# Attention: five projection units of each head move from the head ahead of it to its own first steps

## The chip, the cores and the metric

The kernel runs on all 8 cores of one Trainium2 chip; every core does the same program on its share of the data. The metric is the device time in microseconds (us) of the slowest core, as the median of several runs. PE is the matmul engine (TensorE), DVE the vector engine, ACT the scalar engine, POOL GpSimd, SP the sync engine, which issues transfers.

## What is computed

One layer with an attention branch and a retention branch on the same modulated input. The change is in the attention branch alone, of which this is the core (per head: 128 columns each of q, k, v and z; the latent tokens' q and k are rotated, and the cached keys and values come first):

```python
h = (_layernorm(x, MOD_EPS) * (1.0 + scale) + shift).astype(x.dtype)
proj = h @ p['w_in']
...
qa = _apply_rope(qa, cos, sin)
ka_rot = _apply_rope(ka, cos, sin)
k_all = jnp.concatenate([ctx_k, ka_rot], axis=1)
...
s = jnp.einsum('bqhmd,bkhmd->bmhqk', q, k) * scale
p = jax.nn.softmax(s, axis=-1)
w = p[:, 0] - lam * p[:, 1]
o = jnp.einsum('bhqk,bkhd->bqhd', w, v)
...
oa = oa * lax.rsqrt(jnp.mean(jnp.square(oa), axis=-1, keepdims=True) + LN_EPS)
oa = (oa.reshape(b, n, E_A).astype(x.dtype) * jax.nn.silu(za)) @ p['w_pa']
```

## The kernel before, in words

A core has 20 tiles of 128 tokens: 4 of context (column block 0 of 512 tokens) and 16 latent ones (blocks 1 to 4; queries and gates only for blocks 1 and 2). Nothing here is scheduled by a compiler: each engine's instructions stand in the order in which the code writes them, and semaphores join the engines.

**The start** (`pe_start`, `act_start`, `dve_start`, `pool_start`) takes the tiles in ten pairs, p = 0 to 9. DVE takes statistics (L578, L582), POOL makes the root in four small operations (`root`, L456 to L462), ACT normalizes the tile in place (L502), PE transposes the pair into PSUM in four quarters (`turn`, L539), and ACT (L512, six blocks) and DVE (L608, two blocks) move it out as columns of hT. In each pass p the statistics, roots and normalizations written are those of pair p + 2; each stands behind the eviction of pair p on DVE and ACT.

**A projection unit** (kind, a) is one 128x512 block of head h's q, k, v or z for token block a. It is made in 8 parts (`unit_part`): one 128x512 matmul a part (L768), or for v four of 128x128 (L765), into one of PSUM's banks 6 and 7, used in turn. `unit_read` takes it out on DVE: q and k of block 0 are copied (kind "k" twice), v is copied, z waits for ACT's tanh (`silu_tanh`, L868) before L982. The kinds "qr" and "kr" are rotated: DVE shuffles (L990) and multiplies (L991), then POOL multiplies and adds (`rope`, L1072 and L1078). The next unit in a bank waits for the read of the last one. There are 16 units a head. Those of head 0 are made in the start, behind pairs 2 to 9 (`FIRST_UNITS`, `units_behind`); those of head h + 1 stand between the attention steps of head h (`HEAD_UNITS`), and head 7's steps hold four gate units in their place (`gate_part`, L782, whose weights use the same two buffers WA).

**The attention** has 38 steps a head in six groups of 256 queries (`GROUP_STEPS` 1, 1, 9, 9, 9, 9). A step is 4 score matmuls two steps ahead (L806), one exponential of 128x1024 on ACT (L879), 8 product matmuls (L827), and then whatever `plan_attention` has put behind it. The plan spreads the parts evenly over the head's steps; a group's last step counts double. Behind a group's last products DVE reads them out (`fin`, L1013 to L1024), POOL makes the root (L1100, L1102), DVE scales (`on`, L1049), PE transposes back (`turn` in `pe_attn`, L837, written at the middle of a unit) and DVE multiplies by the gate (L1055). The next group's first products wait for `fin`. After head 7 all engines meet (`meet`), and the retention stage begins at L1191 with weights WR.

POOL also issues the loads of weights. At the first step of head h it waits for that head's last unit and then loads the weights of head h + 2, or in heads 6 and 7 the gate's, in head 7 also two of WR (L1063).

## Time and profile before

| what | value |
|---|---|
| median of 3 runs | 1160.53 us (1160.53 to 1161.56) |
| the profiled execution's own time | 1160.23 us |
| span of its slowest core (core 2) | 1159.2 us; the eight cores 1147.4 to 1159.2 us |
| PE, DVE, ACT, POOL busy | 84%, 47%, 50%, 33% |
| first exponential of head 0, of head 7, first matmul of the next stage | 123.4, 599.3, 661.1 us |
| chain that ended last | PE 65%, issue 10%, DVE 9%, DMA 7%, ACT 5%, POOL 4% |

Head 3 runs from 397.3 to 464.6 us (first exponential to first exponential), head 7 from 599.3 to 651.9 us. All times in the views are of core 2 and count from its first instruction. PEclk is the granted TensorE clock as a share of 2.4 GHz. In a timeline, instructions of one line that follow each other are merged into one row, with their count; the bracket gives the idle time of the engine before the row and what released it. PE's ends are modelled: the distance from a row to the next is the better duration.

### The profile page before, as it was taken

The numbers are of one execution on the slowest core, as the hardware profiler recorded it, in microseconds if no ns is written. First come the engines' busy times: TensorE is split into PE (matmuls) and PEld (weight loads), VectorE is DVE, ScalarE is ACT, GpSimd is POOL, SyncE is SP. The second block draws the span as 40 slices with busy tenths as digits, with TensorE's granted clock in tenths as the row PEclk, the third lists the DMA queues.
The fourth block names the chain that finished last, engine by engine and source line by source line (L and its number), as shares of the span: only waits on it lengthen the run. The fifth ranks groups of instructions, "written<-read, shape, count | busy, mean of one in ns | idle before, by whom it ended". The sixth has DMA issues, their size and how long they took to land.

```text
span 1159.2 us, 26358 instructions; the slowest of 8 cores (1147.4 to 1159.2 us)
## 1 busy us (share of the span) xinstructions
PE 976.3 (84%) x9189; PEld 625.3 (54%) x9296; DVE 550.1 (47%) x1481; ACT 575.4 (50%) x838; POOL 386.8 (33%) x552
## 2 busy tenths in 40 slices
PE   1276888998999999999988699999997298999993
PEld 1255555564655656465555487777775143444441
DVE  1366655537454453745542245555555111223766
ACT  1366566755655665565657446666666111111222
POOL 2235531505133150513320112222222377323556
PEclk9999999999999999999999899999999598999997
DMA  9993501102020110202015022222200757747953
GB/s 175 220 253 61 110 20 19 21 20 38 19 38 20 15 25 20 38 21 38 19 20 74 2 23 34 35 34 32 36 13 6 155 120 143 109 73 123 177 155 145
DMA packets 58032, 78.24 MB, mean 67 GB/s; under 512 B 5552, under 2 KB 48304, under 8 KB 57648
## 3 DMA queue, kind: packets, MB, share of 16 engines
q0 software_dynamic: 42640, 38.80, 25.0%
q1 hardware_dynamic: 13392, 37.30, 9.6%
q8 instruction: 79, 1.29, 0.5%
q10 hardware_dynamic: 1872, 0.44, 0.3%
q14 instruction: 49, 0.40, 0.1%
HBM read 103.80 MB, written 11.53 MB: 99 GB/s over the span
## 4 chain that ended last, share of the span: by engine, by line
PE 65%; issue 10%; DVE 9%; DMA 7%; ACT 5%; POOL 4%; DVEq 0%; SPq 0%; ACTq 0%; POOLq 0%
PE PS L1498 14%; PE PS L827 11%; PE PS L768 9%; PE PS L1191 9%; PE PS L806 6%; PE PS L765 5%; DMA s_WG<-wg 3%; DMA s_wm<-w_mod 3%; PE PS L1483 3%; PE PS L1196 2%; ACT s_E L879 2%; DMA s_XT<-xs 2%; DVE s_oa L1020 1%; ACT s_onr L1303 1%; PE PS L837 1%
## 5 line engine op out<-in xcount | busy, mean ns | idle before, releaser
L879 ACT ACTIVATE s_E<-PS 128x1024 bf16<-128x1024 f32 x304 | 308.8, 1024 | 177.6 <-PE PS L806 175.1
L827 PE MATMUL PS<-s_vS,s_E 128*128 128x129 bf16 x2176 | 168.6, 220 | 13.2 <-ACT s_E L879 7.1
L827 PEld LDWEIGHTS PS<-s_vS,s_E 128*128 128x128 bf16 x2176 | 140.9, 98 | 61.0 <-issue 25.9
L768 PE MATMUL PS<-s_hTa,s_WA 128*128 128x512 bf16 x529 | 146.6, 384 | 14.0 <-DVE s_tza L982 5.0
L1100 POOL TENSOR_TENSOR s_ss<-s_ss,s_eps 128x2 f32<-128x2 f32 x48 | 9.5, 198 | 319.7 <-DVE s_o L1024 319.7
L1498 PE MATMUL PS<-s_hTa,s_WG 128*128 128x512 bf16 x375 | 91.2, 395 | 20.5 <-DMA s_WG<-wg 19.7
L806 PE MATMUL PS<-s_qT,s_kT 64*128 64x256 bf16 x1088 | 106.8, 275 | 0.0
L1191 PE MATMUL PS<-s_WR,s_hTa 128*128 128x256 bf16 x768 | 89.9, 273 | 0.0
L768 PEld LDWEIGHTS PS<-s_hTa,s_WA 128*128 128x128 bf16 x576 | 44.9, 98 | 69.3 <-issue 42.1
L1191 PEld LDWEIGHTS PS<-s_WR,s_hTa 128*128 128x128 bf16 x768 | 73.8, 98 | 7.8
L1072 POOL TENSOR_TENSOR s_rs<-s_rs,s_ropeS 128x512 f32<-128x512 f32 x48 | 61.0, 1270 | 49.0 <-DVE s_rs L990 48.8
L1498 PEld LDWEIGHTS PS<-s_hTa,s_WG 128*128 128x128 bf16 x384 | 38.7, 101 | 69.7 <-issue 28.2
L1520 ACT ACTIVATE s_ta<-PS,s_bgTh 128x512 f32<-128x512 f32 x24 | 16.5, 687 | 107.2 <-PE PS L1498 107.2
L1559 DVE SCALAR_TENSOR_TENSOR s_ta<-s_ta,PS 128x512 f32<-128x512 f32 x24 | 16.5, 688 | 108.8 <-PE PS L1498 108.3
L1616 POOL TENSOR_TENSOR s_mT<-s_ta,s_tr 128x512 bf16<-128x512 f32 x24 | 30.2, 1260 | 90.6 <-DVE s_tr L1563 90.5
L765 PE MATMUL PS<-s_WA,s_hTa 128*128 128x128 bf16 x768 | 53.0, 220 | 3.5 <-DVE s_r L991 3.5
L539 PE MATMUL PS<-s_ident,s_XT 128*128 128x128 f32 x160 | 26.3, 331 | 32.7 <-ACT s_XT L502 31.0
L765 PEld LDWEIGHTS PS<-s_WA,s_hTa 128*128 128x128 bf16 x768 | 43.7, 98 | 15.0 <-issue 14.2
L1278 ACT ACTIVATE s_vr<-PS 128x256 bf16<-128x256 f32 x80 | 30.6, 382 | 41.1 <-DVE s_kd L1337 41.1
L1191 PE MATMUL PS<-s_WR,s_hTb 128*128 128x192 bf16 x512 | 48.1, 253 | 1.2 <-DVEq L375 1.2
L1055 DVE SCALAR_TENSOR_TENSOR s_oagT<-PS,s_gsc,s_tza 128x256 bf16<-128x256 f32 x48 | 23.1, 482 | 51.3 <-PE PS L837 51.3
L1514 ACT ACTIVATE s_Z<-s_Z,s_nbb,s_rsb 128x1024 f32<-128x1024 f32 x12 | 14.9, 1241 | 64.1 <-POOL s_nbb L1596 64.1
(183 smaller groups left out, 1757.9 us busy)
## 6 DMA issues: line engine op xcount, KB each, us to landing
s_WG<-wg POOLq DMA_DIRECT2D x16, 1024.0 KB, 11.3
s_XT<-xs SPq DMA_DIRECT2D x20, 512.0 KB, 11.8
s_WA<-wa POOLq DMA_DIRECT2D x8, 1024.0 KB, 10.1
s_WR<-wr POOLq DMA_DIRECT2D x8, 768.0 KB, 10.3
s_X<-xs SPq DMA_DIRECT2D x12, 512.0 KB, 7.3
y<-s_Z SPq DMA_DIRECT2D x12, 512.0 KB, 2.6
s_wm<-w_mod POOLq DMA_DIRECT2D x4, 1024.0 KB, 29.5
s_Z<-w_out SPq DMA_DIRECT2D x8, 512.0 KB, 10.4
```

The lines of the kernel that those rows point to most:

```text
L539: ins = pe.transpose(t.PS[:, pair_bank(p, k), c0:c0 + 128], t.XT[g % NX][:, kt * 128:(kt + 1) * 128], t.ident)
L765: ins = pe.matmul(PS[:, b, t4 * 128:(t4 + 1) * 128], lhsT=hcols(t, kt, tt * 128, 128), rhs=W[:, kt, c0:c0 + 128], start=(kt == 0), stop=(k ...
L768: ins = pe.matmul(PS[:, b, :], lhsT=W[:, x, c0:c0 + 128], rhs=hcols(t, x, a * 512, 512), start=(x == 0), stop=(x == 7))
L806: ins = pe.matmul(PS[:, (gs % 2) * 2 + m, j * 256:(j + 1) * 256], lhsT=kap[64 * m:64 * m + 64, :], rhs=t.qT[i][64 * m:64 * m + 64, q0:q0 + ...
L827: ins = pe.matmul(PS[:, 4 + qt, m * 256:m * 256 + 129], lhsT=E[:, m, j, qt * 128:(qt + 1) * 128], rhs=vap, start=(kp == 0 and j == 0 and m ...
L879: act.activation(out=t.E[gs % 3], in_=PS[:, b:b + 2, :].rearrange("p m (j q) -> p m j q", j=2), func=AF.Exp, scale=0.125).then_inc(s.ex, 1)
L1072: pool.tensor_tensor(out=t.rs[ri % 2], in0=t.rs[ri % 2], in1=t.ropeS[:, (a - 1) * 512:a * 512], op=ALU.mult).then_inc(s.rope_m, 1)
L1191: ins = pe.matmul(PS[:, b, t2 * 256:t2 * 256 + 256 - c0], lhsT=hcols(t, kt, tt * 128, 128), rhs=t.WR[i][:, kt, c0:256], start=(kt == 0), s ...
L1278: act.activation(out=t.vr[i][:, a * 2:a * 2 + 2, :], in_=pv[:, :, v0:v0 + 128], func=AF.Copy).then_inc(s.b_act, 1)
L1483: ins = pe.matmul(PS[:, tile_bank(tt) + hf, :], lhsT=t.mT[:, kt, tt * 128:(tt + 1) * 128], rhs=W[:, kt, hf * 512:(hf + 1) * 512], start=(k ...
L1498: ins = pe.matmul(PS[:, u % NB4, :], lhsT=W[:, kt, q * 128:(q + 1) * 128], rhs=src[:, kt, tg * 512:(tg + 1) * 512], start=(kt == 0), stop= ...
L1616: pool.tensor_tensor(out=t.mT[:, j, tg * 512:(tg + 1) * 512], in0=t.ta[n % 2], in1=t.tr[n % 2], op=ALU.add).then_inc(s.g_m, 1)
```

## The change

The sixteen units are split. Eleven (`EARLY_UNITS`) are still made a head ahead; five (`LATE_UNITS`: the last keys and values of block 4, the second and third gate block, the second query block) are made between the first steps of their own head. So the start makes 11 units, heads 0 to 6 hold 5 + 11, and head 7 holds 5 and the 4 of the gate. The scores of a head's third group now wait for four ropes instead of six, and there are new waits on single ropes and values at later steps. PE waits at the end of the start for the last pair's eviction, since the late units read it. The loads of weights move from a head's first step to the first step of its fifth group.

```diff
@@ pe_start
+    pe.wait_ge(s.hT_a, len(ACT_BLOCKS) * 10)
+    pe.wait_ge(s.hT_d, len(DVE_BLOCKS) * 10)
@@
-HEAD_UNITS = (("kr", 1), ("qr", 1), ("kr", 2), ("kr", 3), ("kr", 4), ("qr", 2), ("q", 0), ("k", 0), ("v", 0),
-              ("z", 0), ("v", 1), ("v", 2), ("v", 3), ("v", 4), ("z", 1), ("z", 2))
-FIRST_UNITS = ((("q", 0), ("k", 0), ("v", 0), ("z", 0)), (("kr", 1), ("qr", 1), ("v", 1), ("z", 1)),
-               (("kr", 2), ("qr", 2), ("v", 2), ("z", 2)), (("kr", 3), ("v", 3)), (("kr", 4), ("v", 4)))
+EARLY_UNITS = (("kr", 1), ("qr", 1), ("kr", 2), ("kr", 3), ("q", 0), ("k", 0), ("v", 0), ("z", 0), ("v", 1), ("v", 2), ("v", 3))
+LATE_UNITS = (("kr", 4), ("v", 4), ("z", 1), ("qr", 2), ("z", 2))
+FIRST_UNITS = ((("q", 0), ("k", 0), ("v", 0), ("z", 0)), (("kr", 1), ("qr", 1), ("v", 1)), (("kr", 2), ("v", 2)),
+               (("kr", 3), ("v", 3)), ())
@@ plan_attention
-        todo = parts if h < 7 else gates
+        units = [(h, kind, a) for kind, a in LATE_UNITS] + ([(h + 1, kind, a) for kind, a in EARLY_UNITS] if h < 7 else gates)
+        todo = [unit + (x,) for unit in units for x in range(PARTS)]
@@ scores
         if g == 2 and kp == 0:
-            pe.wait_ge(s.rope_add, 6 * (h + 1))
+            pe.wait_ge(s.rope_add, 6 * h + 4)
...
+        if g == 2 and kp == 7:
+            pe.wait_ge(s.rope_add, rope_count(h, "kr", 4))
+        if g == 4 and kp == 0:
+            pe.wait_ge(s.rope_add, rope_count(h, "qr", 2))
@@ products
         if g == 2 and kp == 1:
+            pe.wait_ge(s.u_dve, U2[h, "v", 3] + 1)
+        if g == 2 and kp == 7:
             pe.wait_ge(s.u_dve, U2[h, "v", 4] + 1)
@@ pool_attn
-        if g == 0:
-            pool.wait_ge(s.u_pe, U2[(h,) + HEAD_UNITS[-1]] + 1 if h else U2[(0,) + FIRST_UNITS[-1][-1]] + 1)
+        if g == 4 and kp == 0:
+            pool.wait_ge(s.u_pe, U2[(h,) + LATE_UNITS[-1]] + 1)
```

The places that matter, as the built programs have them (line numbers behind 564 are 2 to 9 higher in the changed kernel).

On DVE in the start, behind pair 5 (the last blocks moved ahead of here were pair 5's, the hTb row is pair 6's): before,

```order
L978 CAST s_vS_64_106<-PS 128x4x128
L982 SCALAR_TENSOR_TENSOR s_tza_55_97<-s_tmpz_71_113,PS 128x512
L608 TENSOR_SCALAR s_hTb_44<-PS,s_scale1T_62,s_shiftT_61 128x256 x2
L578 BN_STATS s_st_46_88<-s_XT_92_134 128x6 x2
L582 BN_AGGR s_mv_89<-s_st_46_88 128x2
L578 BN_STATS s_st_46_88<-s_XT_93_135 128x6 x2
L582 BN_AGGR s_mv_89<-s_st_46_88 128x2
L990 STREAM_SHUFFLE s_rs_68_110<-PS 128x512
```

and now

```order
L987 CAST s_vS_64_106<-PS 128x4x128
L610 TENSOR_SCALAR s_hTb_44<-PS,s_scale1T_62,s_shiftT_61 128x256 x2
L580 BN_STATS s_st_46_88<-s_XT_92_134 128x6 x2
L584 BN_AGGR s_mv_89<-s_st_46_88 128x2
L580 BN_STATS s_st_46_88<-s_XT_93_135 128x6 x2
L584 BN_AGGR s_mv_89<-s_st_46_88 128x2
L999 STREAM_SHUFFLE s_rs_68_110<-PS 128x512
L1000 TENSOR_TENSOR s_r_0_66_108<-PS,s_ropeC_99 128x512
```

The read of the gate unit z 1 (L982), which waits for ACT's tanh, no longer stands between the copy of v 1 and pair 6's eviction and pair 8's statistics. Behind pair 7 the read of z 2 is gone in the same way, and of the two ropes behind pair 6 (L990, L991) one is left.

On PE, from the last pair's transposes into attention (L765 and L768 are units, then L768 and L771; L806, then L813, are scores): before,

```order
L765 MATMUL PS<-s_WA_59_101,s_hTb_44 128x128 [waits hT_a,hT_d,u_dve]
L765 MATMUL PS<-s_WA_59_101,s_hTb_44 128x128 x31
L768 MATMUL PS<-s_hTb_44,s_WA_59_101 128x512 [waits hT_a,hT_d,u_dve]
L768 MATMUL PS<-s_hTb_44,s_WA_59_101 128x512 x7
L765 MATMUL PS<-s_WA_59_101,s_hTb_44 128x128 [waits hT_a,hT_d,u_dve]
L765 MATMUL PS<-s_WA_59_101,s_hTb_44 128x128 x31
L806 MATMUL PS<-s_qT_60_102,s_kT_62_104 128x256 [waits idb,memset,u_dve]
L806 MATMUL PS<-s_qT_60_102,s_kT_62_104 128x256 x7
L827 MATMUL PS<-s_vS_64_106,s_E_80_122 128x129 [waits u_dve,ex]
```

and now

```order
L768 MATMUL PS<-s_WA_59_101,s_hTb_44 128x128 [waits hT_a,hT_d,u_dve]
L768 MATMUL PS<-s_WA_59_101,s_hTb_44 128x128 x31
L813 MATMUL PS<-s_qT_60_102,s_kT_62_104 128x256 [waits hT_a,hT_d,idb,memset,u_dve]
L813 MATMUL PS<-s_qT_60_102,s_kT_62_104 128x256 x7
L836 MATMUL PS<-s_vS_64_106,s_E_80_122 128x129 [waits u_dve,ex]
```

One unit is left of the three, and the first scores have the wait for the whole of hT.

On PE at the end of head 7 (L782, then L785, is the gate; L837, then L846, the turns back; L1191, then L1200, the next stage): before,

```order
L827 MATMUL PS<-s_vS_65_107,s_E_82_124 128x129 x8
L782 MATMUL PS<-s_WA_52_94,s_silB_85 128x512
L827 MATMUL PS<-s_vS_65_107,s_E_80_122 128x129 x8
L782 MATMUL PS<-s_WA_52_94,s_silB_85 128x512
L837 MATMUL PS<-s_identb_49,s_on_89_131 128x128 x2
L837 MATMUL PS<-s_identb_49,s_on_90_132 128x128 x2
L837 MATMUL PS<-s_identb_49,s_on_91_133 128x128 x2
L1191 MATMUL PS<-s_WR_104_146,s_hTb_44 128x192 x64
```

and now

```order
L785 MATMUL PS<-s_WA_52_94,s_silB_85 128x512 x2
L836 MATMUL PS<-s_vS_65_107,s_E_82_124 128x129 x8
L785 MATMUL PS<-s_WA_52_94,s_silB_85 128x512
L836 MATMUL PS<-s_vS_65_107,s_E_80_122 128x129 x8
L785 MATMUL PS<-s_WA_52_94,s_silB_85 128x512 x3
L846 MATMUL PS<-s_identb_49,s_on_91_133 128x128 x2
L1200 MATMUL PS<-s_WR_104_146,s_hTb_44 128x192 x64
```

With nine units in head 7 instead of four there are nine places for a turn, and one is left for the end instead of three.

## Rows read from the trace of the kernel before

**Rows 1.** Stretches: us; busy PE, PEld, DVE, ACT, POOL (x); PEclk; DMA share; GB/s.
```profile
599.30:651.90 52.60, 42.32 (x479) 25.80 (x487) 18.31 (x75) 38.22 (x40) 8.07 (x15) 0.97 0.38 52
397.30:464.60 67.30, 62.89 (x708) 39.41 (x716) 34.14 (x102) 40.01 (x42) 21.49 (x25) 1.00 0.13 25
```

**Rows 2.** Timeline of PE, 56 to 136 us: start, duration, group, [idle before <-releaser].
```profile
89.75 1.91 PE L539 MATMUL PS<-s_ident,s_XT 128*128 128x128 f32 x16
...
97.63 1.89 PE L768 MATMUL PS<-s_hTa,s_WA 128*128 128x512 bf16 x8 [3.67 <-DVE s_tza L982]
...
113.20 3.40 PE L539 MATMUL PS<-s_ident,s_XT 128*128 128x128 f32 x16 [2.44 <-ACT s_XT L502]
116.44 1.95 PE L765 MATMUL PS<-s_WA,s_hTb 128*128 128x128 bf16 x32
...
122.87 0.61 PE L806 MATMUL PS<-s_qT,s_kT 64*128 64x256 bf16 x8
```

**Rows 3.** Timeline of ACT, 60 to 126 us.
```profile
86.65 1.24 ACT L502 ACTIVATE s_XT<-s_XT,s_nbl,s_rsl 128x1024 f32<-128x1024 f32 x1 [0.32 <-POOL s_nbl L462]
...
96.12 0.57 ACT L868 ACTIVATE s_tmpz<-PS 128x512 f32<-128x512 f32 x1
96.60 2.83 ACT L512 ACTIVATE s_hTb<-PS,s_shiftT,s_scale1T 128x256 bf16<-128x256 f32 x6
...
113.34 5.57 ACT L512 ACTIVATE s_hTb<-PS,s_shiftT,s_scale1T 128x256 bf16<-128x256 f32 x12
```

**Rows 4.** Timeline of DVE, 60 to 126 us.
```profile
88.14 1.28 DVE L578 BATCH_NORM_STATS2 s_st<-s_XT 128x6 f32<-128x512 f32 x2
...
91.27 0.67 DVE L978 CAST s_vS<-PS 128x512 bf16<-128x512 f32 x1
96.80 0.69 DVE L982 SCALAR_TENSOR_TENSOR s_tza<-s_tmpz,PS 128x512 bf16<-128x512 f32 x1 [4.86 <-ACT s_tmpz L868]
97.41 0.99 DVE L608 TENSOR_SCALAR s_hTb<-PS,s_scale1T,s_shiftT 128x256 bf16<-128x256 f32 x2
```

**Rows 5.** Timeline of POOL, 60 to 130 us.
```profile
89.17 1.27 POOL L1072 TENSOR_TENSOR s_rs<-s_rs,s_ropeS 128x512 f32<-128x512 f32 x1
...
91.81 0.19 POOL L456 TENSOR_TENSOR s_rsl<-s_mv,s_epsm 128x1 f32<-128x1 f32 x1
...
93.33 0.19 POOL L456 TENSOR_TENSOR s_rsl<-s_mv,s_epsm 128x1 f32<-128x1 f32 x1
...
95.13 0.96 POOL L429 DMA_DIRECT2D s_WA<-wa  x1 [0.25 <-issue]
```

**Rows 6.** Timeline of PE, 540 to 640 us: products that begin steps, and a boundary's wait.
```profile
550.64 0.62 PE L827 MATMUL PS<-s_vS,s_E 128*128 128x129 bf16 x8
...
551.96 0.62 PE L827 MATMUL PS<-s_vS,s_E 128*128 128x129 bf16 x8
...
599.60 0.61 PE L827 MATMUL PS<-s_vS,s_E 128*128 128x129 bf16 x8 [0.28 <-ACT s_E L879]
...
632.18 0.61 PE L827 MATMUL PS<-s_cvb,s_E 128*128 128x129 bf16 x8 [1.03 <-DVE s_oa L1020]
```

**Rows 7.** Timeline of PE, 640 to 680 us: last steps, turns, the next stage.
```profile
641.29 0.61 PE L827 MATMUL PS<-s_vS,s_E 128*128 128x129 bf16 x8
...
643.95 0.61 PE L827 MATMUL PS<-s_cvb,s_E 128*128 128x129 bf16 x8 [1.72 <-DVE s_oa L1020]
...
659.59 0.37 PE L837 MATMUL PS<-s_identb,s_on 128*128 128x128 bf16 x2 [0.86 <-DVE s_oagT L1055]
661.12 7.68 PE L1191 MATMUL PS<-s_WR,s_hTb 128*128 128x192 bf16 x64 [1.16 <-DVEq L375]
```

**Rows 8.** Timeline of all engines, 640 to 664 us: the last normalization on DVE.
```profile
657.33 0.48 DVE L1049 TENSOR_SCALAR s_on<-s_oa,s_ss 128x128 bf16<-128x128 f32 x2 [0.75 <-POOL s_ss L1102]
```

**Rows 9.** DMA issues of the whole span: tile, engine, count, KB, median us to landing.
```profile
s_WA<-w_mod POOLq DMA_DIRECT2D x2, 1024.0 KB, 8.7
```

**Rows 10.** Timeline of all engines, 135 to 160 us: PE waits longest for a rope's read.
```profile
154.97 0.27 PE L837 MATMUL PS<-s_identb,s_on 128*128 128x128 bf16 x2 [2.40 <-DVE s_r L991]
```

More of the change, by code:

```diff
@@ L660, in plan_attention @@
     later, turns = [], []
-    parts = [(kind, a, x) for kind, a in HEAD_UNITS for x in range(PARTS)]
-    gates = [("g", n, x) for n in range(4) for x in range(PARTS)]
+    gates = [(8, "g", n) for n in range(4)]
     weight = sum(g - 1 + LAST_WEIGHT for g in GROUP_STEPS)
@@ L690, in plan_attention @@
                 while emitted < len(todo) and emitted * weight < done * len(todo):
-                    kind, a, x = todo[emitted]
-                    key = ("g", a) if kind == "g" else (h + 1, kind, a)
+                    uh, kind, a, x = todo[emitted]
+                    key = ("g", a) if kind == "g" else (uh, kind, a)
                     if x == 0:
@@ L696, in plan_attention @@
                         turn(post)
-                    post.append(("u", h + 1, kind, a, x))
+                    post.append(("u", uh, kind, a, x))
                     if x == PARTS - 1:
@@ L700, in plan_attention @@
                         if kind == "z":
-                            later.append((gs + 1, ("zz", h + 1, a)))
+                            later.append((gs + 1, ("zz", uh, a)))
                     emitted += 1
@@ L717, in rope_count @@
 def rope_count(h, kind, a):
-    units = HEAD_UNITS if h else [u for group in FIRST_UNITS for u in group]
-    order = [u for u in units if u[0] in ("qr", "kr")]
+    units = (EARLY_UNITS if h else [u for group in FIRST_UNITS for u in group])
+    order = [u for u in tuple(units) + LATE_UNITS if u[0] in ("qr", "kr")]
     return 6 * h + order.index((kind, a)) + 1
@@ L758, in unit_part @@
             pe.wait_ge(s.u_dve, PLAN2.free[h, kind, a])
-        if (kind, a) == (HEAD_UNITS[0] if h else FIRST_UNITS[0][0]):
+        if (kind, a) == (EARLY_UNITS[0] if h else FIRST_UNITS[0][0]):
             pe.wait_ge((s.wa_ld0, s.wa_ld1)[i], 16 * (h // 2 + 1))
@@ L962, in unit_read @@
     dve.wait_ge(s.u_pe, n + 1)
-    if h >= 2 and (kind, a) == HEAD_UNITS[0]:
+    if h >= 2 and (kind, a) == EARLY_UNITS[0]:
         dve.wait_ge(s.av, STEPS * (h - 1))
```

## The prediction

> **What bounds the kernel now.** I read the busy time by stretch first, then the timelines of the start engine by engine, then those of PE in the last head and at its end. Heads 0 to 6 are PE's: in head 3 PE is busy 62.9 of 67.3 us, ACT 40.0 [rows 1]. Head 7 is not: with 32 parts in place of 128 it lasts 52.6 us, with PE busy 42.3, and a short step takes (641.29 - 632.18) / 8 = 1.14 us [rows 6, 7], little over ACT's exponential. So a part costs PE (62.89 - 42.32) / 96 = 0.21 us of busy time, and in head 7 some of that is free.
>
> The start is nobody's. PE sits idle 3.67 us ahead of one unit, because DVE has not read a bank [rows 2]; DVE sat idle 4.86 us ahead of that read, because the tanh was not there [rows 4]; ACT had the tanh written behind the two normalizations of pair 7 [rows 3]; those waited for POOL's roots, which stood behind two ropes of 2.65 us (89.17 to 91.81 is one [rows 5]); and DVE's next statistics stood behind its read. The circle turns once in two pairs. The units' places in the queues set this pace, more than PE's work.
>
> **The change, part by part. Start.** I follow the queues from 88 us, with these durations: a pair's transposes 1.9, a unit 1.7 (v 1.95) [rows 2], a normalization 1.24, six evictions 2.8 [rows 3], two statistics 3.1 (88.14 to 91.27), DVE's evictions 0.9, a v read 0.6, a rope's read 1.3 [rows 4], a root 1.5, a rope on POOL 2.65 [rows 5].
> - Pair 6: its transposes follow v 1 and the normalization that ends at 87.9; they need two banks that ACT frees from 87.8 on, and end at 90.2. kr 2 follows, to 92.3. DVE reads v 1 to 91.9 and, with no tanh to wait for, evicts at once; statistics of pair 8 to 96.0 (before, that began at 97.41 [rows 4]). kr 2's read ends at 97.3.
> - POOL is unchanged up to 96.1, the end of the issue at 95.13 [rows 5]. Roots of pair 8 to 99.2, one rope to 101.9 in place of two, roots of pair 9 to 105.0.
> - ACT is unchanged up to the tanh at 96.12. Evictions of pair 6 to 98.9, normalizations of pair 8 to 101.3, evictions of pair 7 to 104.1, normalizations of pair 9 to 106.6. Evictions of pair 8 to 109.4 and of pair 9 to 112.2.
> - PE: transposes of pair 7 at 96.3 to 98.6, v 2 to 100.6, pair 8 to 103.7, kr 3 to 106.0, pair 9 at 106.6 to 109.0, v 3 to 110.9. The new wait for hT then holds the first scores to about 112.3.
>
> First scores at 112.3 in place of 122.87 are 10.5 us. I take **-10.0**: half a us for transposes at half clock. The tiles of pairs 8 and 9 are wanted 5 us earlier than before or more; nothing in the rows of DVE here waits for a load, so I cost that at nothing; a late tile would push everything by what it is late. The bounds: no more than 10.8; at least 3.9, if pair 9's transposes stay at 113.20 and only the two units behind v 3 go, since ACT's last eviction ends at 113.34 + 5.57 = 118.9 [rows 3] and the scores would start at 119.0.
>
> **Heads 0 to 6** keep 16 units and the same numbers of parts at the same steps; only kinds change places. kr 4 stands where the next head's kr 1 did, v 4 where qr 1 did. One wait goes: each boundary costs 0.28 us on PE for an exponential that z 1's tanh had pushed back [rows 6], and no z stands there now. z 1 now ends in the middle of a nine-step group, where z 0 stood before and in head 6 no wait of PE on ACT is seen. 7 x 0.28 = **-2.0**. As no row shows the new mix, bounds of -2.0 and +2.0. The new waits on ropes and values I cost at nothing: kr 4's last part stands six steps ahead of the scores that need it (2 x 1.32 us and more a step, see below, over 8 us), against a read of 1.3, a rope of 2.65 and one more rope ahead of it, 6.6 us. If that cover goes, it is the rival below.
>
> **Head 7** gets 40 parts more, 72 for 38 steps. In a nine-step group the eight short steps get 13 parts instead of 6: five steps of two, three of one. A step of two takes 551.96 - 550.64 = 1.32 us [rows 6], one of one 1.14. So a group's short steps take 5 x 1.32 + 3 x 1.14 and 0.2 for a turn, 10.2 in place of 9.1: 4 x 1.1 = 4.5. The last steps cost nothing more: there PE waits 1.03 to 1.72 us for DVE's read of the sums [rows 6, 7], which covers two parts more (0.44). z 1 and z 2 put two tanhs of 0.6 on ACT, which paces here: 0 to 1.2, I take 0.5. And head 7's granted clock of 0.97 [rows 1] means some 3.2 us at the lower level, up to 1.6 us lost; PE has more to do now, I take half of it back, 0.8. Sum **+4.2**. The bounds: +2.7, if PE's idle time falls to the 4.4 us of head 3 (42.3 + 8.6 + 4.4 = 55.3), and +8.6, if all 40 parts are paid in full.
>
> The weight loads in head 7 come later. The gate's second half is now issued some 4 us after the last products of the fourth group start (2.66 for DVE's part, up to 1.5 for POOL's), and lands 8.7 us later [rows 9], 12.7 us in all; it is wanted after that last step (2.66, 641.29 to 643.95 [rows 7]), eight short steps (10.2) and another last one, over 15 us. The two WR loads right behind it have some 24 us to the next stage. Nothing, unless the three share the engines badly; other heads have a whole head's length of slack. On POOL only the roots of `fin` stand behind the moved wait, and the last late unit has ended by then.
>
> **The end.** Three turns followed head 7's last products; the last starts at 659.59 and the next stage at 661.12 [rows 7]. With one turn, it starts behind the normalization alone (657.33 + 0.48 [rows 8]), at about 658.1: **-1.5**. Bounds -2.5 and 0.
>
> **Sum:** -10.0 - 2.0 + 4.2 - 1.5 = -9.3. The profiled execution took 1160.23 us, so 1150.9; the median of the runs shown is 0.3 above it: **1151.2 us**.
>
> **Weighed against the skill.** Ahead of pair 9's transposes PE had been idle 2.44 us, and they took 3.40 us in place of 1.91 [rows 2]: the lower clock of 1.2 GHz. The Trainium skill (TensorE: Matmul & The Clock Gate, HAM oscillation) says that PE falls to half clock after gaps in its work and pays again to come back; that speaks against taking five units out of the start. By that rule alone the result would be that of the clock rival below; by the rows, which show the slow set once on this core, it is my -10.0.
>
> **The rivals.**
> - **Clock.** The gaps in the start stay and PE has less to fill them, so pair 9's transposes (+1.5) and v 3 (+1.9, as 1.95 doubles) run at 1.2 GHz right where nothing hides them. For it: the row at 113.20. Against it: ACT, not PE, ends my chain. -9.3 + 3.4 gives 1154.6. 0.12.
> - **The start keeps its pace**: ACT, DVE and POOL still pass 20 tiles in turn, something I have left out ties them, and only the units at the end count. -3.9 - 2.0 + 4.2 - 1.5 = -3.2: 1157.3. 0.12.
> - **Head 7 pays in full**: +8.6. For it: the full heads pay nearly so. Against: PE idles 10.3 of 52.6 us there [rows 1]. -4.9: 1155.6. 0.08.
> - **Slower: kr 4 comes late.** Keys, PE to DVE to POOL to PE, had a head's length before and have six steps now. If POOL or DVE is behind (decays on DVE, ropes in a row), the scores of the third group's eighth step stand, and with them the exponentials. The longest wait for a rope's read in the trace is 2.40 us [rows 10]; at that price in each of 8 heads it is +19.2, -9.3 + 19.2 = +9.9: 1170.4. It decides from 9.3 / 8 = 1.2 us a head. Against it: the margin above. 0.06.
> - **Nothing is left**: the retention stage waits for WR, or the later stages' loads take it all back: 1160.5. Against: those loads are issued by the same queues and shift along. 0.04.
> - That the change doesn't do what it says is excluded by the order of the instructions.
>
> **How the numbers follow.** 0.58 for the forecast. The range: all good bounds give 1147.7; upward it has to reach the clock, the full price and the unchanged pace. 1147.5 to 1158.0 leaves out the two last cases and some of the edges. A measurement of this kernel tells 0.2% (2.3 us) from no change. Faster by more: 0.58 + 0.12 + 0.07 of the full price + 0.09 of the unchanged pace, 0.86. Within 0.2%: 0.04 + 0.03 + 0.01, 0.08. Slower: 0.06.
>
> **What the new profile would show.** The first exponential near 113 instead of 123.4 and no wait of DVE for a tanh behind pairs 5 and 7; heads 1 to 6 at 67.0 to 67.4 us; head 7 at 55 to 58; the next stage 7.7 us behind the last exponential's start in place of 9.2 (651.9 to 661.1). I am wrong if the first exponential is past 117, if PE waits for a rope at the eighth step of each third group, or if head 7 reaches 61.

## The result and the profile after

The changed kernel takes **1155.57 us** (median of 6 runs, 1154.75 to 1158.57) where the kernel before, on the same chip, takes 1160.35 (median of 6, 1159.19 to 1161.56): a ratio of 0.9963, 95% interval 0.9950 to 0.9976. It is faster by 4.8 us; the forecast was 9.3 us. 1155.57 lies inside the range that was given. Executions in which a die ran at a lower clock are left out of every time and ratio here, and where the profiled execution was one of them, the rows come from a core of the other die.

Cut at the same places on all eight cores, medians of the cores in us (end: from the last exponential's start to the next stage's first matmul):

```
                                     before   after   change   forecast
pair 4's transposes -> first exp.     47.8    38.2     -9.6     -10.0
heads 0 to 6                         477.4   479.4     +2.0      -2.0
head 7                                52.0    56.3     +4.3      +4.2
end                                    9.3     7.7     -1.6      -1.5
sum                                                    -4.9      -9.3
```

Three terms of the sum came out within 0.4 us; heads 0 to 6 missed by 4. Head 0 was 3.4 us shorter and heads 1 to 6 together 4.8 us longer (medians again; on core 2 2.7 shorter and 5.3 longer), so the miss lies in heads 1 to 6 and is larger than the line shows. That the sum of -4.9 meets the measured -4.8 is partly luck: in these two profiles pair 4 also began 2.2 us later (75.5 and 77.7 us, medians) and what follows the next stage's first matmul took 0.3 us more, which the table leaves out; after_again below shows that the late beginning was chance. On core 2, whose rows stand ahead of the prediction, heads 0 to 6 take 478.6 us in place of 476.0, and its four terms are -9.6, +2.6, +3.8 and -1.5, together -4.7 (its whole span fell by 14.4 us, 1159.2 to 1144.8, most of that, 11 us, in the later stages, whose length differs by up to 10 us between the cores of one execution). All rows and step lengths below are core 2's.

The start, timelines of PE and ACT of the changed kernel:

```profile
97.71 3.53 PE L539 MATMUL PS<-s_ident,s_XT 128*128 128x128 f32 x16 [3.58 <-ACT s_XT L502]
...
108.81 1.50 PE L539 MATMUL PS<-s_ident,s_XT 128*128 128x128 f32 x12 [1.40 <-ACT s_XT L502]
110.53 0.63 PE L539 MATMUL PS<-s_ident,s_XT 128*128 128x128 f32 x4 [0.21 <-ACT s_hTb L512]
...
114.60 0.61 PE L813 MATMUL PS<-s_qT,s_kT 64*128 64x256 bf16 x8 [1.66 <-ACT s_hTb L512]
```
```profile
94.71 1.24 ACT L502 ACTIVATE s_XT<-s_XT,s_nbl,s_rsl 128x1024 f32<-128x1024 f32 x1 [2.82 <-POOL s_nbl L462]
...
108.47 5.56 ACT L512 ACTIVATE s_hTb<-PS,s_shiftT,s_scale1T 128x256 bf16<-128x256 f32 x12
```

On this core the slow set of transposes has moved from pair 9 (113.20, 3.40 us [rows 2]) to pair 7: 97.71, 3.53 us, at a granted clock of 0.54, so nearly all at the lower level, behind 3.58 us of idleness (four of the eight cores had a slow set at pair 7 before, too). The first scores wait for ACT's evictions of pair 9, as worked out, at 114.60 in place of 112.3; 1.3 us of the difference is pair 4's later beginning on this core.

The heads, by stretch: head 4, now 68.30 us where [rows 1] have 67.30 (their stretch, 397.3 to 464.6, is head 4's and not head 3's, counted from 0; nothing in the sum hangs on it), and head 7:

```profile
388.50:456.80 68.30, 63.80 (x720) 39.50 (x718) 35.38 (x102) 40.03 (x42) 21.50 (x25) 1.00 0.13 25
593.70:650.10 56.40, 50.97 (x580) 30.69 (x578) 24.65 (x85) 38.69 (x40) 13.29 (x19) 1.00 0.35 48
```

Where did 1 us a head come from? Subtracting the start of the products of one step (L827, now L836) from that of the next gives the length of every step. Head 3, the four groups of nine steps:

```
third group   before  2.81 1.53 1.82 1.53 1.54 1.64 1.32 1.53 2.52
              after   2.83 1.54 1.64 1.54 1.97 1.64 1.32 1.53 2.51
fourth group  before  1.53 1.53 1.53 1.82 1.53 1.53 1.53 1.32 3.32
              after   1.53 1.53 1.53 1.89 1.53 1.53 1.53 1.32 3.37
fifth group   before  1.54 1.53 1.64 1.55 1.56 1.56 1.56 1.56 2.52
              after   1.53 1.53 2.58 1.53 1.54 1.53 1.56 1.56 2.52
sixth group   before  1.55 1.56 1.56 1.67 1.54 1.53 1.53 1.97 2.51
              after   1.53 1.54 1.75 1.67 1.56 1.56 1.56 1.56 2.52
```

Two things stand out. The 1.97 of the sixth group's eighth step has not gone, it is now in the third group's fifth. And the fifth group's third step has grown from 1.64 to 2.58 (2.45 to 2.47 in the other heads up to 6: 0.93 us in head 3, 0.82 in each of the six others). The 1.97 first, timeline of PE, head 4, changed kernel:

```profile
405.69 0.61 PE L836 MATMUL PS<-s_vS,s_E 128*128 128x129 bf16 x8 [0.28 <-ACT s_E L888]
```

These products end the fifth step, and they wait for an exponential as those at 599.60 did [rows 6]; z 1's last part is the last of the step ahead of it, and its tanh stands before that exponential on ACT. Then timeline of all engines at the fifth group's third step, head 4, changed kernel:

```profile
430.16 0.73 DVE L999 STREAM_SHUFFLE s_rs<-PS 128x512 f32<-128x512 f32 x1
430.54 0.96 POOL L429 DMA_DIRECT2D s_WA<-wa  x1
...
430.79 0.68 DVE L1000 TENSOR_TENSOR s_r<-PS,s_ropeC 128x512 f32<-128x512 f32 x1
...
431.38 1.71 DVE L1058 TENSOR_SCALAR s_on<-s_oa,s_ss 128x128 bf16<-128x128 f32 x2
431.53 1.28 POOL L1081 TENSOR_TENSOR s_rs<-s_rs,s_ropeS 128x512 f32<-128x512 f32 x1
...
433.24 0.27 PE L846 MATMUL PS<-s_identb,s_on 128*128 128x128 bf16 x2 [0.76 <-DVE s_on L1058]
```

The turn of the fourth group (L846) waits 0.76 us for that group's normalization, whose two halves took 1.71 us. In the kernel before the same place reads (timeline of DVE, head 3):

```profile
371.28 0.69 DVE L977 COPY s_stage_v<-PS 128x512 f32<-128x512 f32 x1 [1.21 <-PE PS L765]
371.89 0.68 DVE L978 CAST s_vS<-PS 128x512 bf16<-128x512 f32 x1
372.49 0.47 DVE L1049 TENSOR_SCALAR s_on<-s_oa,s_ss 128x128 bf16<-128x128 f32 x2
```

v 0 was read there, with no work for POOL behind it; now it is kr 3, and its rope's multiply runs on POOL while DVE normalizes. 1.28 us of multiply from 431.53 ends at 432.81, and the normalization 0.28 us later, which is what one half of it takes. The normalization's record starts 0.15 us ahead of the multiply's, while POOL is still in the weight load's issue (430.54 to 431.50).

Head 7 and the end, timelines of PE and DVE:

```profile
625.58 0.39 PE L813 MATMUL PS<-s_qT,s_ckT 64*128 64x256 bf16 x4 [1.13 <-POOL s_qT L1087]
```
```profile
655.61 0.48 DVE L1058 TENSOR_SCALAR s_on<-s_oa,s_ss 128x128 bf16<-128x128 f32 x2 [0.75 <-POOL s_ss L1111]
...
656.24 0.27 PE L846 MATMUL PS<-s_identb,s_on 128*128 128x128 bf16 x2 [3.75 <-DVE s_on L1058]
...
657.76 1.60 PE L1200 MATMUL PS<-s_WR,s_hTb 128*128 128x192 bf16 x9 [1.25 <-DVEq L375]
```

One turn is left behind the last products, where there were three [rows 7, 8]. In head 7 the new wait for qr 2's rope costs PE 1.13 us, once.

### The profile page after: what moved, and what is told of

The parts are those of the page before. It is cut to its first block, busy times and chain, and to the rows that moved or that the text cites. A ratio compares the mean times of both kernels' runs of the same rounds, so it can differ in the third digit from the quotient of the medians.

```text
span 1154.6 us, 26376 instructions; the slowest of 8 cores (1144.8 to 1154.6 us)
## 1 busy us (share of the span) xinstructions
PE 973.8 (84%) x9191; PEld 624.4 (54%) x9296; DVE 558.8 (48%) x1481; ACT 575.1 (50%) x838; POOL 388.2 (34%) x552
## 4 chain that ended last, share of the span: by engine, by line
PE 64%; issue 9%; DVE 9%; DMA 8%; ACT 5%; POOL 3%; DVEq 0%; another core or an unknown queue 0%; ACTq 0%; POOLq 0%; SPq 0%
PE PS L1507 13%; PE PS L836 10%; PE PS L771 10%; PE PS L1200 9%; PE PS L813 6%; PE PS L768 5%; DMA s_wm<-w_mod 3%; DMA s_WG<-wg 3%; PE PS L1492 3%; PE PS L1205 2%; DMA s_XT<-xs 1%; ACT s_E L888 1%; DVE s_oa L1029 1%; DVE s_r L1000 1%; DMA s_WA<-w_mod 1%
## 5 line engine op out<-in xcount | busy, mean ns | idle before, releaser
L836 PE MATMUL PS<-s_vS,s_E 128*128 128x129 bf16 x2176 | 168.7, 220 | 8.6 <-ACT s_E L888 4.1
L836 PEld LDWEIGHTS PS<-s_vS,s_E 128*128 128x128 bf16 x2176 | 141.6, 98 | 56.3 <-issue 20.6
L771 PE MATMUL PS<-s_hTa,s_WA 128*128 128x512 bf16 x520 | 150.1, 386 | 10.6 <-ACT s_hTa L512 4.7
L813 PE MATMUL PS<-s_qT,s_kT 64*128 64x256 bf16 x1088 | 106.6, 275 | 1.7 <-ACT s_hTb L512 1.7
L1507 PE MATMUL PS<-s_hTa,s_WG 128*128 128x512 bf16 x375 | 88.0, 385 | 18.7 <-DMA s_WG<-wg 18.1
L1200 PE MATMUL PS<-s_WR,s_hTa 128*128 128x256 bf16 x768 | 89.9, 273 | 0.0
L1200 PEld LDWEIGHTS PS<-s_WR,s_hTa 128*128 128x128 bf16 x768 | 73.8, 98 | 7.9
L771 PEld LDWEIGHTS PS<-s_hTa,s_WA 128*128 128x128 bf16 x576 | 43.4, 98 | 63.6 <-issue 42.6
L768 PE MATMUL PS<-s_WA,s_hTa 128*128 128x128 bf16 x768 | 54.1, 220 | 1.7 <-DVE s_r L1000 1.7
L768 PEld LDWEIGHTS PS<-s_WA,s_hTa 128*128 128x128 bf16 x768 | 44.1, 98 | 13.9 <-issue 12.2
L1200 PE MATMUL PS<-s_WR,s_hTb 128*128 128x192 bf16 x512 | 47.6, 251 | 1.2 <-DVEq L375 1.2
L813 PEld LDWEIGHTS PS<-s_qT,s_kT 64*128 64x128 bf16 x1088 | 31.1, 94 | 30.4 <-issue 2.0
```

Of the source, the lines that this page charges most:

```text
L768: ins = pe.matmul(PS[:, b, t4 * 128:(t4 + 1) * 128], lhsT=hcols(t, kt, tt * 128, 128), rhs=W[:, kt, c0:c0 + 128], start=(kt == 0), stop=(k ...
L771: ins = pe.matmul(PS[:, b, :], lhsT=W[:, x, c0:c0 + 128], rhs=hcols(t, x, a * 512, 512), start=(x == 0), stop=(x == 7))
L813: ins = pe.matmul(PS[:, (gs % 2) * 2 + m, j * 256:(j + 1) * 256], lhsT=kap[64 * m:64 * m + 64, :], rhs=t.qT[i][64 * m:64 * m + 64, q0:q0 + ...
L836: ins = pe.matmul(PS[:, 4 + qt, m * 256:m * 256 + 129], lhsT=E[:, m, j, qt * 128:(qt + 1) * 128], rhs=vap, start=(kp == 0 and j == 0 and m ...
L1200: ins = pe.matmul(PS[:, b, t2 * 256:t2 * 256 + 256 - c0], lhsT=hcols(t, kt, tt * 128, 128), rhs=t.WR[i][:, kt, c0:256], start=(kt == 0), s ...
L1507: ins = pe.matmul(PS[:, u % NB4, :], lhsT=W[:, kt, q * 128:(q + 1) * 128], rhs=src[:, kt, tg * 512:(tg + 1) * 512], start=(kt == 0), stop= ...
```

## The experiments

My theories for the lost 4 us: **(A)** kr 3's rope on POOL and the fourth group's normalization on DVE must not overlap; **(B)** a tanh takes an exponential's time if its unit ends at the end of a step. The rivals stand in the expectations. Each edit is against the changed kernel unless said otherwise. Where several units' places change, the table of units per head is a small function (`late_units`).

**rope_waits: the overlap alone is taken away.**

```diff
     pool.wait_ge(s.rope_s, ri + 1)
+    if h and (kind, a) == ("kr", 3):
+        pool.wait_ge(s.on, 2 * (6 * (h - 1) + 3) + 2)
```

> Order of the units as in the changed kernel; the one edit is that POOL's multiply of kr 3's rope waits until the fourth group's normalization on DVE is through. Theory (the two slow each other down when they overlap): normalization back at about 0.48 us, third step of the fifth group from 2.58 to about 1.65 us, 0.9 us a head and about 6 us in all, some 1149.5, the same as with kr 3 moved. Rival (DVE is slow there for what stands ahead of it in its own queue, kr 3's shuffle and product): the normalization stays late, the wait of PE stays, and the time stays at 1155.6 within 1 us.

1146.25 us, ratio to the kernel before 0.9897 (0.9879 to 0.9915). Timeline of all engines, head 3:

```profile
359.01 0.51 DVE L1058 TENSOR_SCALAR s_on<-s_oa,s_ss 128x128 bf16<-128x128 f32 x2
...
359.68 1.26 POOL L1083 TENSOR_TENSOR s_rs<-s_rs,s_ropeS 128x512 f32<-128x512 f32 x1 [0.25 <-DVE s_on L1058]
...
360.05 0.29 PE L846 MATMUL PS<-s_identb,s_on 128*128 128x128 bf16 x2
```

The unit order, the queue of DVE and the weight load are as in the changed kernel, and the step falls from 2.58 to 1.65, PE's wait is gone, heads 0 to 6 take 472.5 us in place of 478.6. A single added wait on POOL, which is busy for 21.5 us of a head's 68.3, wins 6.1 us. The rival (DVE late by its own queue) is out: kr 3's shuffle and product still stand ahead of the normalization.

**kr3_later: kr 3 leaves the place.**

```diff
-EARLY_UNITS = (("kr", 1), ("qr", 1), ("kr", 2), ("kr", 3), ("q", 0), ...
+EARLY_UNITS = (("kr", 1), ("qr", 1), ("kr", 2), ("q", 0), ("kr", 3), ...
```

> kr 3 of the next head and q 0 change places, so that q 0 is read where the fifth group begins and kr 3 three steps later. Theory (the fourth group's normalization on DVE, 1.71 us in place of 0.48, is slow because kr 3's rope runs on POOL beside it): the normalization takes about 0.5 us, PE's wait of 0.76 us for it is gone, the third step of the fifth group falls from 2.58 to about 1.65 us; 0.9 us in each of seven heads, about 6 us less than the changed kernel, some 1149.5. Rival (the new mix costs because DVE or POOL is behind by then for another reason, such as the weight load's issue on POOL): the normalization still starts late or the step stays above 2.2 us, and less than 2 us is won.

1147.78 us, ratio 0.9907 (0.9883 to 0.9931); the step is 1.65 us and heads 0 to 6 take 472.6, the same by another road. The normalization takes 0.90 us here, not 0.5, beside the weight load's issue on POOL, but it starts 0.76 us into its step, where it started 1.37 us in, and nobody waits (timeline of all engines):

```profile
356.10 0.96 POOL L429 DMA_DIRECT2D s_WA<-wa  x1
356.20 0.90 DVE L1058 TENSOR_SCALAR s_on<-s_oa,s_ss 128x128 bf16<-128x128 f32 x2
...
357.85 0.28 PE L846 MATMUL PS<-s_identb,s_on 128*128 128x128 bf16 x2
```

**load_later: the weight load's issue goes elsewhere.**

```diff
-        if g == 4 and kp == 0:
+        if g == 4 and kp == (4 if h < 6 else 0):
             pool.wait_ge(s.u_pe, U2[(h,) + LATE_UNITS[-1]] + 1)
```

> The weight load of heads 0 to 5 is issued from POOL four steps later in the fifth group; nothing else changes. If the issue (0.96 us on POOL ahead of kr 3's rope) is what pushes the rope's multiply onto the normalization, the rope is past its multiply by then: normalization below 1 us, up to 0.9 us less in each of six heads, up to 5 us in all, some 1150.5. If the rope overlaps the normalization with or without the issue, its add does so instead and less than 2 us is won; the third step of the fifth group then stays above 2.2 us.

1151.24 us, ratio 0.9939 (0.9919 to 0.9960). Neither figure was met: the step is 1.95 in the six heads whose load moved, between 1.65 and 2.58. Timelines of DVE, POOL and PE:

```profile
360.84 1.21 DVE L1058 TENSOR_SCALAR s_on<-s_oa,s_ss 128x128 bf16<-128x128 f32 x2
```
```profile
360.50 1.27 POOL L1081 TENSOR_TENSOR s_rs<-s_rs,s_ropeS 128x512 f32<-128x512 f32 x1 [0.44 <-DVE s_rs L999]
```
```profile
362.20 0.27 PE L846 MATMUL PS<-s_identb,s_on 128*128 128x128 bf16 x2 [0.25 <-DVE s_on L1058]
```

The multiply ends at 361.77 and the normalization at 362.05, again 0.28 us later. So this operation does not run slowly beside POOL's, it stands until POOL's instruction is over, and what the issue changes is only when that is. Some two thirds of the stall (0.63 of 0.93 in head 3, 0.51 of 0.82 in the others) came from the 0.96 us by which the issue pushes the rope, one third from the overlap that is there anyway.

The Trainium skill (SBUF — State Buffer, Who interferes with whom) states such a rule: VectorE and GpSimd share one pair of ports, whoever comes first holds it for a whole instruction, and a `tensor_scalar` with source and destination in SBUF can need it, while a VectorE instruction with at most one SBUF input outside the two-port modes does not. The rows agree. The other half of the rule agrees too: DVE's product for the rope, which reads PSUM and one tile of SBUF, starts at 360.25 in load_later and overlaps with POOL's multiply from 360.50 on, and both keep their lengths, 0.67 and 1.27 us.

**z1_second: theory B.**

```diff
+def late_units(h):
+    return (("kr", 4), ("z", 1), ("v", 4), ("qr", 2), ("z", 2)) if h < 7 else LATE_UNITS
```

> z 1 is made second among the late units of heads 0 to 6 (kr 4, z 1, v 4, qr 2, z 2), so that its last part is the first of the three of its step, as z 0's was in the kernel before; head 7 keeps its order. Theory (a tanh costs an exponential's time only if the unit's last part is the last of its step): the fifth step of the third group, 1.97 us in head 3 of the changed kernel, falls to 1.54 and no other step grows; 0.43 us in each of seven heads, about 3.0 us less than the changed kernel, some 1152.5. Rival (ACT has no room for a tanh in any step of three parts): the stall moves to the second step of the group and the time stays at 1155.6 within 1 us.

1150.29 us, ratio 0.9933 (0.9912 to 0.9954). The third group now reads 2.79 1.55 1.84 1.56 1.54: the 1.97 is 1.54, and the step with the unit's last part is 1.55, so no exponential is late there. But the third step went from 1.64 to 1.84, of which nothing was forecast, and heads 0 to 6 win 2.4 us (476.2), not 3.0. In that step PE turns a group into the bank that z 1 has left. Timeline of all engines, z1_second, head 3:

```profile
327.79 0.60 ACT L883 ACTIVATE s_tmpz<-PS 128x512 f32<-128x512 f32 x1 [2.09 <-remote]
...
328.49 0.69 DVE L997 SCALAR_TENSOR_TENSOR s_tza<-s_tmpz,PS 128x512 bf16<-128x512 f32 x1 [0.53 <-ACT s_tmpz L883]
...
329.43 0.27 PE L852 MATMUL PS<-s_identb,s_on 128*128 128x128 bf16 x2
```

The turn starts 0.26 us behind the end of z 1's read, and that read waited for the tanh. In the kernel before the same step took 1.82, with its turn 0.25 us behind the read of kr 1; in the changed kernel v 4's read is long over. So the tanh costs 0.2 us there by the bank that it holds. On ACT the mechanism of B is right. Its price shows in the step behind the one that holds the unit's last part, and where that step has three parts it is: last part first of its step, nothing (z 0 in the kernel before); second of three, 0.2 us (z 0 now, the 1.75 in the sixth group); last of three, 0.43 us (z 1).

**h7_order: the wait in head 7.**

```diff
+def late_units(h):
+    return LATE_UNITS if h < 7 else (("kr", 4), ("v", 4), ("qr", 2), ("z", 1), ("z", 2))
```

> Only head 7's five late units change their order: kr 4, v 4, qr 2, z 1, z 2 in place of kr 4, v 4, z 1, qr 2, z 2. Theory (PE's wait of 1.13 us ahead of the fifth group's scores in head 7 is qr 2's rope, which ends a few steps too late there): with qr 2 a unit earlier the eighth step of the fourth group falls from 2.30 to about 1.3 us and head 7 from 56.4 to about 55.2-55.4. z 1 then ends at the end of its step, as it does now, so its tanh goes on costing about 0.4-0.6. Rival (POOL or DVE is behind in head 7 for another reason): the wait stays, or moves to the rope of kr 4, and head 7 stays within 0.3 us of 56.4. Of the whole time 1 us is too little to be told from the runs; the rows decide.

1154.12 us, ratio 0.9939 (0.9915 to 0.9963). The eighth step of the fourth group falls from 2.30 to 1.10; the step behind z 1, now at another place, takes 1.97 where it took 1.76 (my expectation had its place wrong: its last part was first of two, and is now last). Timeline of PE:

```profile
620.84 0.62 PE L842 MATMUL PS<-s_vS,s_E 128*128 128x129 bf16 x8 [0.71 <-ACT s_E L894]
```

Head 7 is 55.6 us in place of 56.4, 0.8 won of 1.0 to 1.2: the rope was the wait. z 1's tanh costs 0.44 us in the one place, where the step behind it has two parts (1.32 without a tanh), and 0.87 in the other, where it has one (1.10): -1.20 - 0.44 + 0.87 is the 0.8.

**z1_in_start: what sets the start's pace.**

```diff
-FIRST_UNITS = (..., (("kr", 1), ("qr", 1), ("v", 1)), ...
+FIRST_UNITS = (..., (("kr", 1), ("qr", 1), ("v", 1), ("z", 1)), ...
+def late_units(h):
+    return LATE_UNITS if h else (("kr", 4), ("v", 4), ("qr", 2), ("z", 2))
```

> Head 0's z 1 goes back into the start behind v 1, and out of head 0's late units. The queue theory (a circle PE to ACT to DVE sets the start's pace, and z 1's tanh behind two normalizations is its slowest link): from pair 4's first transposes to the first exponential, 38.3 us in the changed kernel and 47.9 in the kernel before, goes up by about 3.8 us to some 42. The rival (what PE computes is what counts, each unit the same): it goes up by one fifth of the 9.6 us that five units were worth, 1.9, to about 40.2. Head 0 gets 1.5 us shorter in both; the whole time goes up by 2.3 or by 0.4.

1163.6 us, ratio 1.0034 (1.0005 to 1.0063), by the two ratios some 8 us above the changed kernel where 0.4 or 2.3 was expected. From pair 4 to the first exponential it takes 41.4 us on the median of the cores, +3.2: nearer the circle's 3.8 than PE's share of 1.9. So z 1 alone is worth a third of the 9.6 us; z 2, the other tanh, was not tried apart. And the link named is back, timeline of DVE:

```profile
94.82 0.67 DVE L993 CAST s_vS<-PS 128x512 bf16<-128x512 f32 x1
100.34 0.69 DVE L997 SCALAR_TENSOR_TENSOR s_tza<-s_tmpz,PS 128x512 bf16<-128x512 f32 x1 [4.86 <-ACT s_tmpz L883]
```

Those are the 4.86 us of [rows 4]. I had head 0 wrong: it is 3.8 us longer (70.5 from 66.7), not 1.5 shorter. All later units of head 0 come at other steps. The largest piece of the growth is one step of 6.07 us, in which PE's turn waits for a normalization that stands on DVE behind the serial chain for the decay constants (timeline of PE):

```profile
150.96 0.27 PE L852 MATMUL PS<-s_identb,s_on 128*128 128x128 bf16 x2 [4.05 <-DVE s_on L1064]
```

And ropes on POOL fall beside the links of such chains (timeline of DVE):

```profile
135.09 0.68 DVE L1006 TENSOR_TENSOR s_r<-PS,s_ropeC 128x512 f32<-128x512 f32 x1
135.68 0.95 DVE L944 TENSOR_SCALAR s_lgsel<-s_rdsel 128x8 f32<-128x8 f32 x1
136.74 2.68 DVE L948 SCALAR_TENSOR_TENSOR s_lgsel<-s_lgsel,s_rdsel 128x8 f32<-128x8 f32 x7
```

One operation on 8 columns takes 0.95 us where one of the same line took 0.16 in the changed kernel. In the comparison itself head 0 is 2.7 us shorter after the change than before (66.7, 69.4 on core 2), which I had not forecast either; that DVE's chains are the cause there too is argued, and was not tried apart. Its length is also not firm: between the cores and executions of one kernel it lies from 66.6 to 68.7 us in the changed one and from 69.4 to 70.9 in the one before.

**after_again: what varies.** No edit.

> The changed kernel once more, unedited, to see what varies. If the later beginning of pairs 2 and 4 in its first profile (60.1 and 78.1 us on the mean of the cores in place of 58.3 and 75.3) is chance, they come out elsewhere, within 72 to 80 for pair 4, while the stretch from pair 4 to the first exponential stays at 38.2 and the steps of heads 3 to 6 repeat within 0.02 us; if it belongs to the change, they come out at 60 and 78 again. Time 1155.6 within 1.5.

A single run, 1152.49 us, so the time expected was missed by 3.1 us; the kernel before took 1155.19 to 1158.77 on this chip, also less than in the comparison, and the difference of the two stays near 5 us. Pair 4 starts at 73.5 to 76.7 us, where it was 76.2 to 80.7 in the first profile, so the late start there was chance. The stretch from there to the first exponential is 38.2 again, and head 3's step of 2.58 is 2.60. Head 0 on core 2 is 68.0 in place of 66.7.

**wait_order: the three together.** `late_units` gives (kr 4, z 1, v 4, qr 2, z 2) for heads 0 to 6 and h7_order's row for head 7, and POOL waits as in rope_waits.

> Three of the edits together: POOL's multiply of kr 3 behind the normalization, z 1 second in heads 0 to 6, qr 2 ahead of z 1 in head 7. If the parts are independent, the savings add: 6.1 us in the heads by the wait (472.5 from 478.6 us for heads 0 to 6), 0.2 us a head by z 1, 1.1 in head 7; about 8 us less than the changed kernel and 13 less than the kernel before, some 1146. If they share a stall, the sum is less than the better one alone plus 1 us.

1145.15 us, ratio 0.9860 (0.9832 to 0.9889). Heads 0 to 6 take 470.2 us (-8.4), head 7 55.6 (-0.8): 9.2 us, where rope_waits, z1_second and h7_order won 6.1, 2.4 and 0.8; the parts are independent.

**before_v1: is any of this due to the move?** Against the kernel before:

```diff
-HEAD_UNITS = (..., ("q", 0), ("k", 0), ("v", 0), ("z", 0), ("v", 1), ...
+HEAD_UNITS = (..., ("q", 0), ("v", 1), ("v", 0), ("z", 0), ("k", 0), ...
```

> The kernel before, with all sixteen units still a head ahead; only k 0 and v 1 of each head change places, so that v 1 (one copy, 0.69 us) and not k 0 (two) is read ahead of the fourth group's sums. Theory (the length of that last step is set by the read that stands ahead of the sums on DVE, whichever unit it is, and has nothing to do with the units standing between a head's own steps): last step of the fourth group from 3.32 to about 2.66, heads 2 to 6 from 67.4 to 66.7, some 4.5 us less than the kernel before, 1155.8. Rival (the step is long in the kernel before for another reason, such as v 0's place): it stays above 3.2 and the time is 1160 within 1 us.

The last step of the fourth group falls from 3.32 to 2.66 us, and heads 3 to 6 to 66.7 to 66.8: the row that was forecast. Heads 0 to 6 are 471.5 us in place of 476.0; head 7 gives back 1.2 us on the median of the cores (53.2 for 52.0). The median of seven runs is 1153.9 us, but one of them took 1168.67 and the ratio, 0.9992 (0.9953 to 1.0031), is too uncertain to show a gain; the other six lie between 1152.06 and 1156.39, the kernel before's between 1155.19 and 1158.77. By the rows, the kernel before had nearly as much to win by two units' places as by the whole change.

**q0_v1 and v3_late: an order chosen by these rules.** q0_v1 has wait_order's late units without POOL's wait, and ahead of them

```diff
+EARLY_UNITS = (("kr", 1), ("qr", 1), ("q", 0), ("v", 1), ("kr", 2), ("kr", 3), ("k", 0), ("v", 0), ("z", 0), ("v", 2), ("v", 3))
```

> The next head's units ahead of it in the order kr 1, qr 1, q 0, v 1, kr 2, kr 3, k 0, v 0, z 0, v 2, v 3, with z 1 second and head 7's order as in the run beside it, and no wait of POOL. Theory (what counts is which unit's read stands on DVE where a group ends): with q 0 (one copy of 0.69 us) ahead of the fourth group's sums in place of kr 2 (shuffle and product, 1.3 us) the last step of the fourth group falls from 3.37 to about 2.75 us; with v 1 at the next place and both ropes three and five steps later, the normalization takes about 0.5 us and the third step of the fifth group 1.65. Together 1.5 us a head, some 10.7 in all and 1.1 in head 7: about 12 us less than the changed kernel, some 1143. Rival (the last step of 3.37 us is PE's own, or the ropes now collide with another read): the last step stays above 3.2, or a step of the fifth group grows by 0.5 or more.

1140.46 us, ratio 0.9818 (0.9783 to 0.9854). Timelines of DVE and PE at the end of the fourth group:

```profile
348.83 0.69 DVE L983 CAST s_qT<-PS 128x512 bf16<-128x512 f32 x1 [2.98 <-PE PS L779]
349.44 0.17 DVE L1030 RECIPROCAL s_rr<-PS 128x4 f32<-128x4 f32 x1
```
```profile
351.22 0.61 PE L844 MATMUL PS<-s_cvb,s_E 128*128 128x129 bf16 x8 [0.27 <-DVE s_oa L1037]
```

The last step is 2.66 us (3.37), the normalization's step 1.65, and z 0, whose last part is now first of its step, costs nothing (1.54 for 1.75). Heads 0 to 6 take 463.9 us, 14.7 less than in the changed kernel, where 10.7 was worked out for the two steps alone; z 1's place (2.4 us in z1_second) and z 0's (0.2 us a head) come on top.

v3_late keeps that order, and from head 1 on makes kr 4 a head ahead and v 3 first among the late units; the waits on v 2 and on the ropes are counted to match, and the new wait is

```diff
+        if h and g == 2 and kp == 5:
+            pe.wait_ge(s.u_dve, U2[h, "v", 3] + 1)
```

> On top of the order with q 0 and v 1 ahead of the two ropes: from head 1 on, kr 4 is made in the head ahead (behind z 0) and v 3 takes its place as the first late unit, with a wait for v 3 ahead of the products of the third group's sixth step. Theory (the first step of the third group, 2.79 us where a step of three parts and a turn is 1.65, is long because the turn's bank is held by kr 4, whose shuffle and product stand behind two normalizations on DVE): v 3 needs one copy of 0.69 us in place of 1.4, so the step falls to about 2.1; the fifth group keeps its steps. 0.7 us in each of heads 1 to 7, head 7 less, some 4 us: 1136 to 1137 where the run before it had 1140.6. Rival (the turn waits for its own normalization, or kr 4 now collides with the sums at the head's end): the step stays above 2.6, or the last step of the sixth group grows past 2.9, and the time is 1140 or more.

The first step of the third group is 2.16 us (2.79), heads 0 to 6 take 461.4. The forecast of 2.1 holds, though the rival is right in part: PE's turn there now waits 0.47 us for a normalization, and the last step of head 0 has grown from 2.51 to 3.74, so the heads win 2.5 us and not 4. It takes 1133.9 to 1134.3 us, ratio 0.976 (0.967 to 0.985): the fastest version here, some 24 us below the kernel before on the same chip.

## Why the prediction was right and wrong

- **Start, -10.0: right**, -9.6 measured. The queue walk ended with ACT's last eviction, and the wait of the first scores shows it. The slow transposes at half clock came, at pair 7 and not pair 9; I had allowed 0.5 us. z1_in_start shows that for z 1 the circle through ACT's tanh, more than PE's work, is the cost (3.2 us for one of five units); for the other four the walk is borne out by the sum alone. The clock rival and the rival of an unchanged pace are out.
- **Heads 0 to 6, -2.0: wrong**, +2.0 on the median of the cores, and +4.8 in heads 1 to 6 alone, which lasted 68.3 to 69.5 us on core 2 where I had put 67.0 to 67.4. This is the step that failed, in both its halves. I wrote that the kinds only change places, and so priced a unit by PE's parts alone, which are equal. The place of a unit also decides what DVE and POOL do at that moment. kr 3 landed in front of a normalization, 0.93 us in head 3 and 0.82 in the six others, 5.8 us (rope_waits: 6.1 come back). And I wrote that z 1 "ends in the middle of a nine-step group, where z 0 stood before": true of the group, not of the step. Its last part ends a step, z 0's began one, and so the 0.4 us of the head boundary moved to the third group in place of going; z 0, which now ends second of three, costs another 0.2 a head. The bounds of -2.0 and +2.0 around an unseen mix were just short on core 2 (+2.6), and head 0 won 2.7 us against them, which nothing in the sum had foreseen: luck.
- **Head 7, +4.2: right in size, partly by luck**, +4.3 (3.8 on core 2). Short steps take 1.10 and 1.32 us as worked out. The tanh of z 1 costs 0.44 of the 0.5 allowed. I had put the waits on ropes at nothing, and one costs 1.2 us with its step. The clock parts the cores in two: in the kernel before, four had 1.00 in this stretch and took 51.3 to 51.5 us, four had 0.97 and took 52.6; in the changed kernel all had 1.00, and seven of the eight took 56.3 to 56.5. At the same clock the move costs 5.0, as the sum has it without its clock term (4.2 + 0.8); the clock gave back 1.2 us on core 2 and nothing on four others. Inside the 5.0 two misses met: the wait of 1.2 that I left out, and short steps that grew by some 3.4 and not 4.5.
- **The end, -1.5: right**, -1.6.
- **Head 7 pays in full, the rival at 1155.6:** its number is the measured one, by accident. Head 7 grew by 4.3 us and not by 8.6.
- **kr 4 late, the slower rival:** PE never waits for kr 4's rope at the third group's eighth step; the margin of six steps held. **Nothing for the gate's load** held as well: it lands in 9.2 us, and no wait for it is seen.

## What to carry to other kernels

Where every step of a software pipeline is filled with interchangeable pieces, a piece is priced on each engine that its completion calls, at the step where it completes: what is read, by whom, and what that read stands in front of. Before a reorder, go through the places where a group ends (sums, normalization, turn) and ask which piece's read comes ahead of them, and whose bank the turn takes; a short single copy belongs there, a two-operation read or one that starts a second engine does not. Here that was worth 15 to 17 us in the heads, over three times the 4.8 us of the change itself.

## What was not expected of the hardware

VectorE's scaling from SBUF to SBUF does not share with GpSimd's multiply but stands until it is over: a pair of 128x128 operations took 1.71, 1.21 and 0.51 us as the GpSimd multiply of 1.27 us began beside it, a little ahead of it, or after it, and in both overlapping cases ended 0.28 us after the multiply did. The issue of a weight load from the GpSimd queue goes with a longer pair, too (0.90 us at 356.20 in kr3_later). A pair that stands beside a multiply is in the kernel before, too (1.34 us at 355.56), and there PE did not wait for it.

A delay that stays open: the last step of the fifth group takes 3.02 us in head 5 of the changed kernel, and 2.87 in head 3 of q0_v1 and v3_late, in place of 2.52. In the first DVE starts the scaling behind a reciprocal 0.35 us late, in q0_v1 the reciprocal itself. It repeats at the same place in repeated profiles of one program and moves with the program.
